# Query and key tiles turned by transposing transfers in place of TensorE, in a two-block model kernel

## The edit

Seven of block one's eight tiles per layer (all but q5), and both tiles of retention, are no longer turned by TensorE. ScalarE splits the rotated float32 tile into two planes of 16-bit halves (2048 values a partition), SyncE issues one transposing transfer, and ScalarE joins the turned halves into `kT`, `qT`, `rkT` or `rqT` with two copies of 1024 halves each. The PSUM banks of these tiles, their eviction and the waits of TensorE on them go. `QK_SPLIT` and `QK_MERGE` give ScalarE's counts; the transfer is issued at SyncE's count split + 3. Several semaphores are merged, with the same order.

```diff
-        QK_BANK = (6, 6, 6, 6, 4, 6, 4, 6)
-        QK_OUT = (17, 23, 29, 35, 46, 48, 48, 49)
+        QK_SPLIT = (12, 20, 26, 32, 42, 44, 46)
+        QK_MERGE = (14, 24, 30, 34, 46, 47, 48)
+        QK_LAST = 47
+        RET_SPLIT, RET_MERGE = (6, 8), (9, 11)
...
+            def turn_qk(l, c):
+                for n, at_c in enumerate(QK_SPLIT):
+                    if c == at_c + 3:
+                        sp.wait_ge(qk_split.sem, qk_split.at(l, n + 1))
+                        sp.dma_start_transpose(qk_turn[n].rearrange("p (m r) -> p m r", r=P), qk_half[n])\
+                            .then_inc(qk_turned[n % 2].sem, 16)
...
-                for n, (name, i, e, at_c) in enumerate(QK):
-                    if c == at_c:
-                        pe.wait_ge(roped.sem, roped.at(l, n + 1))
...
-                        for hh in range(4):
-                            for t in range(T):
-                                last = turn(ps[:, b + hh // 2, (hh % 2) * S + t * P:(hh % 2) * S + (t + 1) * P],
-                                            ev[e][:, t, tok(hh)])
-                        last.then_inc(qk_ps.sem, 1)
+                if c == QK_LAST:
+                    pe.wait_ge(roped.sem, roped.at(l, 8))
+                    pe.wait_ge(o_ready.sem, o_ready.at(l, 4))
+                    for hh in range(4):
+                        for t in range(T):
+                            last = turn(ps[:, 6 + hh // 2, (hh % 2) * S + t * P:(hh % 2) * S + (t + 1) * P], ev[QK[7][2]][:, t, tok(hh)])
+                    last.then_inc(qk_ps.sem, 1)
...
-                            nc.scalar.activation(o, ps[:, b:b + 2, :].rearrange("p b (j s) -> p (b j) s", j=2), ACT.Copy)\
-                                .then_inc(qk_out.sem, 1)
+                    for n in range(7):
+                        if c == QK_MERGE[n]:
+                            act.wait_ge(qk_turned[n % 2].sem, qk_turned[n % 2].at(l, 16 * (n // 2 + 1)))
+                            if n == 4:
+                                act.wait_ge(score_ps.sem, score_ps.at(l, 4))
+                            name = QK[n][0]
                             o = kT if name[0] == "k" else qT[:, int(name[1]) // 2]
+                            for t in range(T):
+                                ins = nc.scalar.activation(
+                                    o[:, :, tok(t)].bitcast(U16).rearrange("p j (r h) -> p h j r", h=2),
+                                    qk_turn[n].rearrange("p (h t j r) -> p h t j r", h=2, t=T, j=4)[:, :, t], ACT.Copy)
+                            ins.then_inc(qk_out.sem, 1)
+                        if c == QK_SPLIT[n]:
+                            act.wait_ge(roped.sem, roped.at(l, n + 1))
+                            nc.scalar.activation(qk_half[n].rearrange("p (h n) -> p h n", h=2),
+                                                 words_of(ev[QK[n][2]]).rearrange("p n h -> p h n"), ACT.Copy).then_inc(qk_split.sem, 1)
...
-                if c == 5:
-                    pe.wait_ge(rev_out, 1)
-                    pe.wait_ge(start_weighted.sem, start_weighted.at(L + l, 4))
-                    pe.wait_ge(rotated.sem, rotated.at(l, 1))
-                    heads_to_cols(4, ev2[0]).then_inc(ret_t_ps.sem, 1)
-                if c == 7:
-                    pe.wait_ge(rotated.sem, rotated.at(l, 2))
-                    heads_to_cols(6, ev2[1]).then_inc(ret_t_ps.sem, 1)
...
-                    for n, at_c in enumerate((7, 9)):
-                        if c == at_c:
-                            act.wait_ge(ret_t_ps.sem, ret_t_ps.at(l, n + 1))
-                            b = 4 + 2 * n
-                            nc.scalar.activation((rkT, rqT)[n], ps[:, b:b + 2, :].rearrange("p b (j s) -> p (b j) s", j=2), ACT.Copy)\
-                                .then_inc(ret_t_out.sem, 1)
+                    for n in range(2):
+                        if c == RET_SPLIT[n]:
+                            act.wait_ge(rotated.sem, rotated.at(l, n + 1))
+                            nc.scalar.activation(ret_half[n].rearrange("p (h n) -> p h n", h=2),
+                                                 words_of(ev2[n]).rearrange("p n h -> p h n"), ACT.Copy).then_inc(ret_split.sem, 1)
+                        if c == RET_MERGE[n]:
+                            act.wait_ge(ret_turned[n].sem, ret_turned[n].at(l, 16))
+                            for t in range(T):
+                                ins = nc.scalar.activation(
+                                    (rkT, rqT)[n][:, :, tok(t)].bitcast(U16).rearrange("p j (r h) -> p h j r", h=2),
+                                    ret_back[n].rearrange("p (h t j r) -> p h t j r", h=2, t=T, j=4)[:, :, t], ACT.Copy)
+                            ins.then_inc(ret_t_out.sem, 1)
```

More of the change, by code:

```diff
@@ L208, in build, with words @@
         DR = [early(f"decay_rows{t}", 1, 8 + 4 * t, HPG * P, F32R) for t in range(T)]
+        def words(name, at_col, shape):
+            return nc.alloc_sbuf_tensor_at(name, [P, *shape], U16, offset=x_at + at_col * 4)
         BC0 = cut(2048)
@@ L216, in build @@
         gate_a = Y0.rearrange("p (t n) -> p t n", t=T)
+        BTOK_AT = at[0]
         btok = cut(512).rearrange("p (g n) -> p g n", g=GROUPS)
@@ L220, in build @@
         yoff = cut(512)
+        Q_AT = at[0]
         Q0 = cut(3072)
@@ L224, in build @@
         ac = Q0[:, 1024:2048].rearrange("p (i k t n) -> p i k t n", i=2, k=2, t=T)
-        def words(name, at_col, shape):
-            return nc.alloc_sbuf_tensor_at(name, [P, *shape], U16, offset=x_at + at_col * 4)
         ac_words = [Q0[:, 1024 + i * 512:1536 + i * 512].bitcast(U16).rearrange("p (n h) -> p n h", h=2) for i in range(2)]
@@ L240, in build @@
         sc1, sc0 = E0[:, 0:768], E0[:, 768:1152]
+        qk_half = [early("qk_halves0", 0, 0, 2 * T * 512, U16)[:, :], early("qk_halves1", 0, 4, 2 * T * 512, U16)[:, :],
+                   words("qk_halves2", E_AT, [2 * T * 512])[:, :], words("qk_halves3", E_AT, [2 * T * 512])[:, :],
+                   words("qk_halves4", BTOK_AT, [2 * T * 512])[:, :], words("qk_halves5", BTOK_AT + 1024, [2 * T * 512])[:, :],
+                   words("qk_halves6", BTOK_AT, [2 * T * 512])[:, :]]
+        qk_turn = [early("qk_turned0", 0, 4, 2 * T * 512, U16)[:, :], early("qk_turned1", 1, 4, 2 * T * 512, U16)[:, :],
+                   words("qk_turned2", Q_AT + 2048, [2 * T * 512])[:, :], early("qk_turned3", 0, 20, 2 * T * 512, U16)[:, :],
+                   early("qk_turned4", 1, 20, 2 * T * 512, U16)[:, :], early("qk_turned5", 0, 20, 2 * T * 512, U16)[:, :],
+                   early("qk_turned6", 1, 20, 2 * T * 512, U16)[:, :]]
         pT = E0[:, 1152:1536]
@@ L274, in build @@
         rv = cut(1024).rearrange("p (t n) -> p t n", t=T)
+        MV_AT = at[0]
         mv = cut(1024).rearrange("p (t n) -> p t n", t=T)
@@ L278, in build @@
         kvs = cut(512).rearrange("p (h n) -> p h n", h=4)
+        ST_AT = at[0]
         sT = cut(1024).rearrange("p (t h n) -> p t h n", t=T, h=4)
@@ L283, in build @@
         rt = cut(1024).rearrange("p (t n) -> p t n", t=T)
+        ROWS2_AT = at[0]
         rows2 = cut(2048).rearrange("p (t n) -> p t n", t=T)
+        ret_half = [words(f"ret_halves{n}", (ST_AT, MV_AT)[n], [2 * T * 512])[:, :] for n in range(2)]
+        ret_back = [words(f"ret_turned{n}", ROWS2_AT + 1024 * n, [2 * T * 512])[:, :] for n in range(2)]
         msc = early("block_scores", 0, 4, 4 * (S + P))
@@ L349, in build @@
         step_ps = signal("step_ps", 5)
-        btok_ps = signal("btok_ps", 1)
-        cb_ps = signal("cb_ps", 1)
+        bc_ps = signal("bc_ps", 2)
         xt_ps = signal("xt_ps", GROUPS)
@@ L357, in build @@
         yt_ps = signal("yt_ps", 2 * GROUPS)
-        qk_ps = signal("qk_ps", 8)
+        qk_ps = signal("qk_ps", 1)
+        qk_split = signal("qk_split", 7)
+        qk_turned = [signal("qk_turned0", 16 * 4), signal("qk_turned1", 16 * 3)]
         score_ps = signal("score_ps", 8)
@@ L440, in build @@
         ple_done = signal("ple_done", 1)
-        ret_t_ps = signal("ret_t_ps", 2)
+        ret_split = signal("ret_split", 2)
+        ret_turned = [signal(f"ret_turned{n}", 16) for n in range(2)]
         rev_ps = sem("rev_ps")
-        kv_ps = signal("kv_ps", 1)
-        s_ps = signal("s_ps", 1)
-        inner_ps = signal("inner_ps", 1)
+        mix_ps = signal("mix_ps", 6)
         mo_t_ps = signal("mo_t_ps", 2)
-        msc_ps = signal("msc_ps", 1)
-        mpt_ps = signal("mpt_ps", 1)
-        mo_ps = signal("mo_ps", 1)
         tile2_out = signal("tile2_out", NT2)
@@ L519, in four, with words_of @@
             return ap.rearrange("p (j n) -> p j n", j=4)
+        def words_of(ap):
+            return ap.rearrange("p t n -> p (t n)").bitcast(U16).rearrange("p (n h) -> p n h", h=2)
         def half_of(i):
@@ L564, in _ @@
                         load(l * CHUNKS1 + c, c % RING, l * BLOCKS1 + c, 0, CH)
+                    turn_qk(l, c)
                     if l == 0 and c == 2:
@@ L595, in _ @@
```

(86 more changed lines are left out.)

## The program it belongs to

```
# block one, each layer
z, xbc, dt_raw, q, k, v, g_ssd, g_attn = split(rms_norm(h) @ w_in)
y_ssd  = ssd_mixer(z, xbc, dt_raw, ...)
y_attn = dilated_attention_mixer(q, k, v, cos, sin)     # q: 3 patterns x 8 heads x 128, k: 8 heads x 128
...
# block two, each layer
rq, rk, rv, rz, mq, mk, mv, mz = split(rms_norm(x) @ w_in)
r_out = retention(rotary(rq), rotary(rk), rv, gain)     # 4 heads x 128
```

## Where the time went without the edit

| | |
|---|---|
| profiled execution, its own time | 1561.74 us |
| its span in the trace | 1559.9 us |
| TensorE (PE) busy | 1542.2 us, 99% |
| VectorE (DVE) busy | 1014.2 us, 65% |
| ScalarE (ACT) busy | 917.8 us, 59% |
| chain of waits that ended last | PE 87%, DVE 6%, ACT 4% |
| ScalarE busy, from 120 to 180 us | 41.50 of 60.00 us |
| VectorE busy, from 120 to 180 us | 45.62 of 60.00 us |
| DMA engines busy, from 120 to 180 us | 0.40 |
| DMA engines busy, from 520 to 580 us (feed-forward) | 0.69 |
| granted TensorE clock | 1.00 in every slice |

### One profiled run, no edit

How to read it: one execution, slowest core, us unless ns; L and a number is a source line. 1 busy time by engine, 2 the same in 40 slices (tenths; PEclk the granted TensorE clock), 3 DMA queues, 4 the chain that set the end, 5 groups by cost and what they waited for, 6 DMA issues and landing times.

```text
span 1559.9 us, 19401 instructions
## 1 busy us (share of the span) xinstructions
PE 1542.2 (99%) x7894; PEld 1304.5 (84%) x7894; DVE 1014.2 (65%) x1324; ACT 917.8 (59%) x1118; POOL 21.1 (1%) x15
## 2 busy tenths in 40 slices
PE   7999999999999999999999999999999999999998
PEld 7888888888888888988888888888888888888887
DVE  6978766645665554787886665565555576677565
ACT  5766766464356663667666555336665455656564
POOL 1000000000000000000000000000000010001000
PEclk9999999999999999999999999999999999999999
DMA  7443444344357675444444434445767564436441
GB/s 271 167 157 140 159 162 162 140 157 163 139 211 224 202 222 189 163 162 147 152 163 149 164 145 162 145 179 200 218 185 236 207 237 163 153 137 228 162 143 74
DMA packets 62960, 270.68 MB, mean 174 GB/s; under 512 B 27639, under 2 KB 28568, under 8 KB 32408
## 3 DMA queue, kind: packets, MB, share of 16 engines
q1 hardware_dynamic: 61768, 267.01, 48.6%
q10 hardware_dynamic: 1104, 2.43, 0.4%
HBM read 261.69 MB, written 1.84 MB: 169 GB/s over the span
## 4 chain that ended last, share of the span: by engine, by line
PE 87%; DVE 6%; ACT 4%; issue 3%; DMA 0%; ACTq 0%; DVEq 0%
PE ps L609 23%; PE ps L611 23%; PE ps L610 23%; PE ps L614 4%; DVE w_low L1596 2%; PE ps L888 2%; PE ps L889 2%; PE ps L890 2%; ACT w_high L1138 2%; PE ps L741 2%; DVE conv L1682 1%; DVE scratch L1887 1%; PE ps L795 1%; PE ps L716 0%; PE ps L746 0%
## 5 line engine op out<-in xcount | busy, mean ns | idle before, releaser
L1596 DVE TENSOR_TENSOR w_low<-w_raw,w_high 128x2048 fp32r<-128x2048 f32 (+1 forms) x250 | 561.8, 2248 | 426.0 <-ACT w_high L1138 350.7
L609 PE MATMUL ps<-w_high,u_high 128*128 128x512 f32 x1376 | 548.3, 398 | 0.5 <-DVE w_low L1596 0.5
L1138 ACT ACTIVATE w_high<-w_raw 128x2048 fp32r<-128x2048 f32 (+1 forms) x196 | 368.8, 1882 | 293.9 <-PE ps L611 280.5
L611 PE MATMUL ps<-w_high,u_low 128*128 128x512 f32 x1376 | 537.0, 390 | 0.0
L610 PE MATMUL ps<-w_low,u_high 128*128 128x512 f32 x1376 | 536.1, 390 | 0.0
L611 PEld LDWEIGHTS ps<-w_high,u_low 128*128 128x128 f32 x1376 | 258.3, 188 | 55.2
L609 PEld LDWEIGHTS ps<-w_high,u_high 128*128 128x128 f32 x1376 | 258.6, 188 | 54.1 <-issue 1.9
L610 PEld LDWEIGHTS ps<-w_low,u_high 128*128 128x128 f32 x1376 | 258.8, 188 | 52.9 <-issue 1.9
L609 PE MATMUL ps<-w_high,b_high 128*128 128x512 f32 x384 | 152.1, 396 | 0.0
L611 PE MATMUL ps<-w_high,b_low 128*128 128x512 f32 x384 | 149.8, 390 | 0.0
L610 PE MATMUL ps<-w_low,b_high 128*128 128x512 f32 x384 | 149.6, 389 | 0.0
(11 more groups left out here) (235 smaller groups left out, 1406.4 us busy)
## 6 DMA issues: line engine op xcount, KB each, us to landing
w_raw<-in_stream SPq DMA_DIRECT2D x238, 1024.0 KB, 4.8
w_raw<-in_stream SPq DMA_DIRECT2D x12, 512.0 KB, 4.1
par<-in_pars SPq DMA_DIRECT2D x4, 269.0 KB, 5.8
h<-in_x SPq DMA_DIRECT2D x4, 256.0 KB, 4.9
ple_gain<-in_ple_g ACTq DMA_DIRECT2D x2, 512.0 KB, 5.1
out<-h SPq DMA_DIRECT2D x4, 256.0 KB, 2.0
scratch<-in_const SPq DMA_DIRECT2D x1, 768.0 KB, 7.5
rev<-scratch ACTq DMA_DIRECT2D x1, 768.0 KB, 3.5
```

What stands on the lines that cost most here:

```text
L609: nc.tensor.matmul(o, hi, whi, start=start, stop=False, **kw)
L611: return nc.tensor.matmul(o, lo, whi, start=False, stop=stop, **kw)
L1138: nc.scalar.activation(WH[:, c % RING, 0:n], W[:, c % RING, 0:n], ACT.Copy).then_inc(high_ready, 1)
L1596: return nc.vector.tensor_tensor(out=o, in0=a, in1=b, op=op)
```

## A guess before measuring

TensorE was taken to bound the kernel, busy 1542.2 of 1559.9 us. From 1562.9 us, 15.8 us of removed work came off and 2 us of new idle was added: 1549 us, between 1545.5 and 1558.

## On the chip

Run time stayed within half a per cent, down by 0.42%.

| | before | after |
|---|---|---|
| time, median (lowest to highest) of 7 runs | 1562.92 (1561.62 to 1564.72) us | 1556.21 (1553.75 to 1559.07) us |
| profiled execution, own time; its span | 1561.74; 1559.9 us | 1556.42; 1554.6 us |
| ratio of the times | | 0.9958, 95% interval 0.9948 to 0.9969 |
| TensorE matmuls | 7894 | 7750 |
| ScalarE busy | 917.8 us | 975.4 us |

Faster by 6.7 us, where 13.9 us were forecast. The time lies inside the forecast range of 1545.5 to 1558 us, but the gain is less than half of the likeliest case.

What follows compares the result with a forecast made beforehand.

Steps and rivals of the forecast that it cites:

- the likeliest case: Whole kernel: predicted time of 1549 us; faster by over 0.2% was given a chance of 0.87.
- The removed work: TensorE, 18 turned tiles: eight transposes and a slower product step, 0.88 us a tile, 15.8 us off the path.
- The new idle of TensorE: TensorE, whole kernel: 2 us of added idle for late transfers, ScalarE waiting in order and crowded counts.
- counts 46 to 48: ScalarE's queue: these counts also hold three joins, a split and an eviction, covered by the 2 us of idle.
- the weights' high part comes late: ScalarE may wait a few microseconds for a transfer, delaying the next high part; covered by the 2 us of idle.
- ScalarE's share: Block one's projections: ScalarE's busy share rises from about 0.7 to 0.8, most new work filling idle time.
- The transfers: Transposing transfers of double size: land in 9 to 12 us; split and join two counts apart, about 11 us.
- ScalarE's extra work: ScalarE, each tile: split about 2.0 us plus joins 2.7 us less eviction about 1.0 us; 3.7 us, 67 us in all.

## Afterwards

### Why half of the forecast gain arrived

**The removed work was right.** The forecast took 0.88 us of TensorE for each of 18 turned tiles, 15.8 us, all on the path. Followed product by product, the trace after moves ahead by 0.87 to 0.91 us at every one of the 18 tiles, 15.9 us in all. With ScalarE's small copy of the turned probabilities put ahead of the new work, the kernel took 1548.21 us, 14.5 us under the kernel before (1562.67 us beside it).

**The new idle of TensorE was the step that failed.** The forecast said: "I take 2 us of new TensorE idle for all of it". TensorE lost 7.7 us, two times 3.84 us, one for each layer of block one, and that is the main cause of the missing gain. At count 46 ScalarE first joins k1 (2.4 us from start to start) and splits q3 (1.8 us), and only then copies the turned probabilities (0.48 us) for which TensorE stands waiting. Before, that copy was done 2.06 us before TensorE asked. Now TensorE waits 2.01 us. Then the granted clock falls to half for 3.4 us, which costs about 1.6 us; the rest, about 0.3 us, goes in starting again. Moving that one copy ahead, with all else the same, brought the time from 1556.21 to 1548.21 us. Moving only the split behind it brought 1548.89 us. Doing the split twice brought 1562.69 us. Delaying the same copy in the kernel before by four repeats of an older copy, without a single new transfer, made a stop of 2.07 us in each layer and cost 5.2 us; its trace has 4.7 us at the two stops.

**The forecast looked at the wrong consumer.** It named counts 46 to 48 as crowded, but asked only whether the weights' high part comes late, and judged by ScalarE's share (0.7 to 0.8 of the stretch; it measured 45.12 of 60 us, 0.75, from 120 to 180 us). The high parts have a ring of three slots before TensorE runs dry, and hardly ran late: waits on the low part behind them were 4.8 us in all after and 4.2 us before. The small copy has no ring: TensorE turns the probabilities at its count 44 and asks for the copy at its count 45, so ScalarE has the time of one chunk to make it. A mean busy share cannot show this; the distance between that copy's end and TensorE's demand, 2.06 us, was in the trace before, and 4.2 us in place of 0.91 us were about to be put ahead of it, while TensorE would come up to 0.88 us sooner (in the trace 0.73 us: 5.70 us after ScalarE began the high part ahead of the copy, where it was 6.43 us).

**The transfers never made ScalarE wait at a join.** The forecast put them at 9 to 12 us and thought that ScalarE may wait a few microseconds for them. They landed in 7.2 us (block one) and 7.6 us (retention) at the median and 9.4 us at most, and ScalarE waited 0.0 us for them. ScalarE's extra work was put at 67 us and measured 57.6 us (975.4 less 917.8).

**The clock was left out.** The forecast counted an idle microsecond as one. In the changed kernel a stop of 2.0 us cost 3.84 us both times. In the delayed kernel before, a stop of 2.07 us cost 2.3 us both times, since the clock stayed full. With the split done twice, a stop of 3.94 us cost 5.8 us. What decides whether the clock falls stays open; between 2.0 and 2.07 us it was not the length of the stop. Executions of one kernel differ in it too: of the changed kernel's seven, the fastest (1553.75 us) had a mean granted clock of 0.999 and the slowest (1559.07 us) 0.996, against 0.998 in the profiled one.

**What else the two traces show.** The tiles gave 15.9 us and the two stops took 7.7 us, which leaves 8.2 us; the spans differ by 5.3 us. Of the 2.9 us between, 1.5 us go in the first 20 us, before any changed work: products of 256 columns started 0.21 us apart, at half clock, until 15.6 us in the trace after, and 0.12 us apart from 13.2 us on in the trace before. Another 1.1 us go at 574 us, where TensorE stopped 0.74 us for a low part in the feed-forward. Ahead of that part ScalarE had waited 1.29 us, at 566.7 us, for one of the feed-forward's own transposing transfers, which it did not at that join in the kernel before. The kernel with the small copy first stopped in the same place for 0.59 us; the ones with the copy between joins and split and with the split done twice did not stop. Whether the new transfers have a part in it is not shown. The last 0.4 us go in two places, 0.3 us of them at 275 us, where TensorE waited 0.49 us for another of the small copies; each kernel with the change has that wait.

### What to carry to other kernels

When work is moved off a saturated engine, list what stands behind the new work in the helper's queue at each place. For each such item read from the trace before how long ahead of its demand it is ready; compare this with the new work's length, not the helper's mean share. Put short results that the saturated engine waits for ahead of long work that has counts to spare, and count a stop of a dense TensorE as its length and, in case the clock falls, about 1.8 us more: here 2.0 us cost 3.84 us and 3.94 us cost 5.8 us.

### What the runs showed of the hardware

- After a stop of 2.0 us in a stream of dense products the granted clock fell to half for 3.4 us, in both layers of the changed kernel, while after 2.07 us in the delayed kernel before it stayed full in both layers (windows of 4.3 us behind the stop show 0.63 and 1.00). After 3.94 us it fell, in both layers.
- The clock also fell with no stop of TensorE. In the changed kernel with the small copy put ahead of joins and split, products behind eight matmuls of 33 partitions (2.8 us, from 1244.17 us; the first row below is the last four of them) started 0.43 us apart, and 1.56 us were lost; in the delayed kernel before, the same products lost 1.58 us, and in the changed kernel nothing. So the same instructions can end in either.

```profile
1245.56 1.45 PE L1012 MATMUL ps<-scratch 33*128 33x384 f32 x4
1246.94 0.52 PE L641 MATMUL ps<-w_high,u_high 128*128 128x512 f32 x1
...
1248.11 0.63 PE L641 MATMUL ps<-w_high,u_high 128*128 128x512 f32 x1
1248.54 0.63 PE L642 MATMUL ps<-w_low,u_high 128*128 128x512 f32 x1
```

- A transposing transfer of 2048 halves a partition landed in 7.2 us at the median (14 of them), one of 1024 in 6.1 us (22 of them): twice the data took 1.1 us more.
